# Down pass of a PEER layer on one core: element fetches one beside each row, eight batches, additions from block 8

## The chip, the cores and the metric

One core of a Trainium2 chip. The time is the device time of one execution in microseconds (us); the median of several runs counts.

## The reference

Two trunk layers of a gated-branch decoder over 512 prompt tokens and 8 decode tokens (520 columns, model width 1024). What the change touches is the end of each layer, the retrieval of experts: for each token 8 heads pick 16 of 16384 single-neuron experts, and the layer sums them.

```python
    def one_block(xb):
        q = (xb @ w_query).reshape(PEER_BLOCK, PEER_HEADS, 2, D_KEY_HALF)
        s = jnp.einsum('thpk,hpnk->thpn', q, sub_keys).astype(jnp.float32)
        ...
        g = jax.nn.softmax(best, axis=-1)
        u = expert_u[idx]
        v = expert_v[idx]
        a = jax.nn.gelu(jnp.einsum('td,thkd->thk', xb, u))
        return jnp.einsum('thk,thkd->td', (g * a.astype(jnp.float32)).astype(v.dtype), v)
```

That is: out[token] = sum over its 128 picks of gate x gelu(x . u[pick]) x v[pick].

## The kernel before

The program is written engine by engine, with semaphores; the order on each engine is the order of the code, and nothing is scheduled by a planner. Both layers run through one loop body.

**Up pass.** 128 blocks of experts; for each, TensorE multiplies a tile of `peer_u` with all 520 tokens and ScalarE writes the gelu to `hid`. SyncE stores it for the down pass: columns 0 to 391 in `hidden_dram`, columns 392 to 519 (128 tokens, GT) in `hid_tok`. Meanwhile VectorE works out the picks. For the last 128 tokens it leaves, for each token (a partition) and each of its 128 picks, the index of the row of `peer_v` (`at_v`), the index of the hidden value in `hid_tok` (`at_e`) and the gate (`gate_tok`).

**Down pass.** Two things run beside each other.

- *The first 392 tokens, dense.* For each of 128 blocks SyncE loads a weight tile (`raw`, four slots); when TensorE is through with block b, ScalarE casts the tile of block b + 4 to `w_hi` (line 750) and VectorE subtracts for `w_lo` (line 841); SyncE then loads the next tile into the slot. Groups of four blocks share a hidden tile: ScalarE loads it with its gates (lines 760, 761), VectorE multiplies them (line 1225, in the first block of a group of four), ScalarE casts the high half and VectorE subtracts the low half (line 1232, in the third block of a group) and then signals TensorE (line 1233). TensorE (lines 1565 to 1567) does 24 matmuls of 128x392 for each block, and waits at the first of each group for that signal.
- *The last 128 tokens, by picks.* For each pick k, GpSimd fetches one row of 4 KB of `peer_v` for every token (`gather_row`, line 499, five buffers: row k is issued when row k - 5 has been added) and one hidden value for every token (`gather_hidden`, line 503, 4 bytes for each of 128 partitions). VectorE multiplies hidden values and gates in batches (`weigh`, line 1248) to `coef`, and adds coef x row to `acc_tok` (`add_row`, line 1242; the first at line 1239). The function `adds_at(block)` spreads the 128 additions evenly over the blocks FIRST_ADD to LAST_ADD; in VectorE's program they stand behind the split of that block.

GpSimd fetches the first five rows in the up pass. When all of `hid_tok` is stored it issues 32 elements in one go, then for each further row the row and two elements, until the elements are used up (48 rows), and then rows alone. A batch is 32 picks; `weigh` waits for a semaphore of its own for each batch. An addition stands in VectorE's queue ahead of the split of the next block, so that whatever it waits for holds that up too.

Of the kernel before, what the change touches and what calls it, by code (L numbers as in the profile page):

```python
# [55 lines left out]
PICKS = HEADS * TOPK  # L56
ROWS = 5
# [24 lines left out]
    return l * -(-(PICKS - k % ROWS) // ROWS) + (k // ROWS + 1)  # L82


FIRST_ADD, LAST_ADD = 10, 126


def adds_at(block):

    n = LAST_ADD - FIRST_ADD  # L90

    def by(b):
        return min(max(-(-(b - FIRST_ADD) * PICKS // n), 0), PICKS)

    return range(by(block), by(block + 1))


assert [k for b in range(NBLK) for k in adds_at(b)] == list(range(PICKS))
QUARTER = PICKS // 4

PAR = {}
_at = 0
# [39 lines left out]
def build(nc, stream, x_t, c_t, final_g, ada_params, params, hist_b, hist_c, sub_keys,  # L142
# [7 lines left out]
    with ExitStack() as ctx:  # L150
# [4 lines left out]
        def sem(name):  # L155
            return ctx.enter_context(nc.semaphore(name))
# [152 lines left out]
        at_ready = sem("at_ready")  # L309
        row_in = [sem(f"row_in{s}") for s in range(ROWS)]  # L310
        row_used = sem("row_used")
        elem_in = [sem(f"elem_in{q}") for q in range(4)]
        acc_taken, tok_prod, pm_clear = sem("acc_taken"), sem("tok_prod"), sem("pm_clear")
        down_in = [sem(f"down_in{b}") for b in range(3)]
        gated, ghi_ready, g_ready = sem("gated"), sem("ghi_ready"), sem("g_ready")
# [110 lines left out]
        def _(pool):  # L426
# [16 lines left out]
            with pool.Fori(0, DEPTH) as l:  # L443
# [52 lines left out]
                def gather_row(k):  # L496
                    pool.wait_ge(row_used, l * PICKS + (k + 1))
                    pool.sem_inc(passed, 1)
                    pool.indirect_dma_start(rows[:, k % ROWS, :], None, rows_v, bass.IndirectOffsetOnAxis(ap=at_v[:, k:k + 1], axis=0)  # L499
                                            ).then_inc(row_in[k % ROWS], 16)  # L500

                def gather_hidden(k):
                    pool.indirect_dma_start(hid_pick[:, k:k + 1], None, hid_elems, bass.IndirectOffsetOnAxis(ap=at_e[:, k:k + 1], axis=0)  # L503
                                            ).then_inc(elem_in[k // QUARTER], 16)

                def one_lo(n):
                    pool.wait_ge(one_ready, l * NSUB + (n + 1))
# [12 lines left out]
                for s in range(4):  # L520
                    pool.wait_ge(hid_out[s], (l + 1) * (32 * NBLK // 4) + 1)
                pool.sem_inc(passed, 1)
                for k in range(QUARTER):
                    gather_hidden(k)
                for k in range(ROWS, PICKS):
                    gather_row(k)
                    for e in range(QUARTER + 2 * (k - ROWS), min(QUARTER + 2 * (k - ROWS) + 2, PICKS)):
                        gather_hidden(e)

            pool.wait_ge(early_out, DEPTH * 16 * (2 + BC))  # L530
            pool.wait_ge(late_out, DEPTH * 16 * (1 + BC))
# [302 lines left out]
        def _(dve):  # L834
# [3 lines left out]
            def split(l, m, s):  # L838

                dve.wait_ge(hi_ready, l * NT + m + 1)  # L840
                tt(ring(False, s), raw[:, s], ring(True, s).bitcast(F32), ALU.subtract).then_inc(lo_ready, 1)  # L841
# [49 lines left out]
            with dve.Fori(0, DEPTH) as l:  # L891
# [151 lines left out]
                for b in range(3):  # L1043
                    for step in range(12):
                        n = T_BR + 12 * b + step
                        if not (step < 4 or 6 <= step < 10):
                            q = (step - 4) if step < 6 else step - 8
# [174 lines left out]
                def gate_times_hidden(g):  # L1222
                    hid_of, gate_of = group_in(g)
                    dve.wait_ge(down_in[g % 3], (l * -(-(32 - g % 3) // 3) + g // 3 + 1) * 32)
                    own.link(tt(hid_of.rearrange("p j (b t) -> p j b t", t=GB), hid_of.rearrange("p j (b t) -> p j b t", t=GB),
                                gate_of.rearrange("p b (j t) -> p j b t", t=GB), ALU.mult))
                    dve.sem_inc(gated, 1)

                def gated_lo(g):
                    hi, lo = gated_parts(g)  # L1230
                    dve.wait_ge(ghi_ready, l * 32 + (g + 1))
                    own.link(tt(lo[:, :, :], group_in(g)[0][:, :, :], hi[:, :, :].bitcast(F32), ALU.subtract))
                    dve.sem_inc(g_ready, 1)  # L1233

                def add_row(k):
                    v = rows[:, k % ROWS, :]
                    dve.wait_ge(row_in[k % ROWS], row_turns(l, k) * 16)
                    if k == 0:
                        dve.tensor_scalar(acc_tok[:, :], v, coef[:, 0:1], None, ALU.mult).then_inc(row_used, 1)
                    else:  # L1240
                        dve.wait_ge(row_used, l * PICKS + k + ROWS)
                        dve.scalar_tensor_tensor(out=acc_tok[:, :], in0=v, scalar=coef[:, k:k + 1], in1=acc_tok[:, :],  # L1242
                                                 op0=ALU.mult, op1=ALU.add).then_inc(row_used, 1)

                def weigh(q):
                    a = slice(q * QUARTER, (q + 1) * QUARTER)
                    dve.wait_ge(elem_in[q], (l + 1) * (16 * QUARTER))
                    own.link(tt(coef[:, a], hid_pick[:, a], gate_tok[:, a], ALU.mult))

                for block in range(NBLK):  # L1250
# [17 lines left out]
                for block in range(NBLK):  # L1268
                    g, j = divmod(block, 4)
                    if block + 4 < NBLK:  # L1270
                        split(l, T_ED + 4 + block, j)
                        if j == 0:
                            gate_times_hidden(g + 1)
                        if j == 2:
                            gated_lo(g + 1)
                    for k in adds_at(block):
                        if k % QUARTER == 0:
                            weigh(k // QUARTER)
                        add_row(k)
                    if block % 8 == 7:  # L1280
                        own.restart()
# [405 lines left out]
```

## Time and profile before

| | us |
|---|---|
| median of 3 runs | 4564.91 (4558.14 to 4581.02) |
| the profiled execution | 4564.34 |
| its span, first to last instruction | 4562.6 |
| TensorE busy | 4168.6 (91%) |
| VectorE busy | 2733.0 (60%) |
| ScalarE busy | 1363.0 (30%) |
| GpSimd busy | 1034.2 (23%) |

The down passes are the stretches from 1677 to 2259 and from 3919 to 4522 us of the span. Engines: PE is TensorE, DVE VectorE, ACT ScalarE, POOL GpSimd, SP SyncE; a q behind the name (DVEq) is an instruction of its queue that is not counted as busy, as a semaphore event. The matmuls are pipelined, so the start of one matters more than its duration.

### The profile page before, as it was taken

The page shows a single profiled execution, that of the slowest core. Times are in us where ns is not written, and L with a number is a line of the kernel's source. Part 1 is how long each engine was busy: PE and PEld are TensorE (multiplying, and loading weights), DVE is VectorE, ACT ScalarE, POOL GpSimd, SP SyncE. Part 2 cuts the span into 40 slices and gives each one's busy share as a digit, 9 for nine tenths or more (in the row PEclk, how much of TensorE's full clock was granted, in tenths as well). Part 3 has the DMA queues.
Part 4 walks back from the last instruction along what each step waited for, and adds up shares of the span by engine and source line. Part 5 has one row for each costly group of instructions (what it writes and reads, how often), then busy time and mean ns, then how long its engine had stood idle before and what let it go on. Part 6 is the DMA issues. An engine that isn't in the chain of part 4 may idle for free.

```text
span 4562.6 us, 79318 instructions
## 1 busy us (share of the span) xinstructions
PE 4168.6 (91%) x29440; PEld 3955.0 (87%) x29440; DVE 2733.0 (60%) x4371; ACT 1363.0 (30%) x2001; POOL 1034.2 (23%) x793
## 2 busy tenths in 40 slices
PE   4997998899999999999959889799999999898997
PEld 1786898899999999899838769799999999898997
DVE  1256547966766436677622565488667663376776
ACT  2221223333333332233222113333333333222332
POOL 0045000000122117732200620000002220278321
PEclk8998999999999999999979999899999999999998
DMA  4243221354455568899624432214444455588994
GB/s 141 100 112 102 84 84 56 107 159 136 126 190 176 178 203 285 300 348 350 224 95 126 110 107 79 70 64 147 136 139 142 170 183 199 163 306 293 359 344 156
DMA packets 304236, 781.05 MB, mean 171 GB/s; under 512 B 36352, under 2 KB 159616, under 8 KB 301488
## 3 DMA queue, kind: packets, MB, share of 16 engines
q1 hardware_dynamic: 187344, 483.65, 32.5%
q10 hardware_dynamic: 69600, 154.15, 9.3%
q0 software_dynamic: 47104, 141.00, 9.1%
q8 instruction: 88, 1.44, 0.1%
q14 instruction: 100, 0.82, 0.1%
HBM read 655.79 MB, written 122.88 MB: 171 GB/s over the span
## 4 chain that ended last, share of the span: by engine, by line
PE 69%; DVE 11%; issue 8%; POOL 5%; DMA 3%; ACT 2%; SPq 0%; DVEq 0%; another core or an unknown queue 0%; ACTq 0%; POOLq 0%
PE pg L1317 15%; PE pg L1320 15%; PE pg L1318 15%; PE pm L1352 4%; PE pm L1526 4%; POOL hid_pick L503 4%; DMA raw<-stream 3%; PE pg L1565 2%; PE pm L1567 2%; PE pg L1566 2%; PE pm L1566 2%; PE pg L1567 2%; PE pm L1565 2%; DVE ys L1000 2%; DVE w_lo L841 1%
## 5 line engine op out<-in xcount | busy, mean ns | idle before, releaser
L1317 PE MATMUL pg<-a_hi,w_hi 128*128 128x260 f32 x6400 | 1706.1, 287 | 127.8 <-DVEq L872 40.6
L1318 PE MATMUL pg<-a_lo,w_hi 128*128 128x260 f32 x6400 | 1685.4, 285 | 0.0
L841 DVE TENSOR_TENSOR w_lo<-raw,w_hi 128x1024 fp32r<-128x1024 f32 x688 | 858.9, 1250 | 1294.3 <-ACT w_hi L750 765.1
L1317 PEld LDWEIGHTS pg<-a_hi,w_hi 128*128 128x128 f32 x6400 | 1226.0, 192 | 145.8 <-issue 110.0
L1320 PE MATMUL pg<-a_hi,w_lo 128*128 128x260 f32 x6400 | 1302.1, 285 | 0.0
L1318 PEld LDWEIGHTS pg<-a_lo,w_hi 128*128 128x128 f32 x6400 | 1223.0, 191 | 0.3
L1320 PEld LDWEIGHTS pg<-a_hi,w_lo 128*128 128x128 f32 x6400 | 999.4, 191 | 0.0
L750 ACT CAST w_hi<-raw 128x1024 fp32r<-128x1024 f32 x504 | 529.3, 1050 | 857.9 <-PE pm L1567 647.4
L499 POOL DMA_INDIRECT rows<-stream,at_v x256 | 299.9, 1171 | 853.4 <-issue 457.9
L548 ACT ACTIVATE hid<-pg 128x260 f32<-128x260 f32 x512 | 170.4, 385 | 956.5 <-PE pg L1320 953.1
L509 POOL TENSOR_TENSOR one_j<-one_j,g_lo 128x1024 fp32r<-128x1024 f32 x98 | 185.9, 1897 | 1080.9 <-DVEq L1220 1080.9
L1242 DVE SCALAR_TENSOR_TENSOR acc_tok<-rows,coef,acc_tok 128x1024 f32<-128x1024 f32 x254 | 327.1, 1288 | 96.6 <-DMA rows<-stream,at_v 56.7
L503 POOL DMA_INDIRECT hid_pick<-hid_tok,at_e x256 | 309.5, 1209 | 332.0 <-DMA hid_tok<-hid 254.6
L542 ACT CAST w_hi<-raw 128x1024 fp32r<-128x1024 f32 x184 | 192.4, 1049 | 333.0 <-PE pg L1320 257.6
L1352 PE MATMUL pm<-raw,cond_silu 128*9 128x512 f32 x384 | 191.3, 656 | 91.2 <-DMA raw<-stream 87.6
L1352 PEld LDWEIGHTS pm<-raw,cond_silu 128*9 128x9 f32 x384 | 35.6, 96 | 228.6 <-issue 228.2
L1565 PE MATMUL pg<-h_hi,w_hi 128*128 128x392 f32 x512 | 180.6, 353 | 32.7 <-DVEq L1233 30.0
L1565 PE MATMUL pg<-a_hi,w_hi 128*128 128x392 f32 x512 | 179.9, 351 | 21.7 <-DVEq L1233 21.2
L1526 PE MATMUL pm<-one_j,one_i 128*128 128x128 f32 x1568 | 185.9, 271 | 0.0
L1526 PEld LDWEIGHTS pm<-one_j,one_i 128*128 128x128 f32 x1568 | 183.4, 191 | 0.0
L1566 PE MATMUL pg<-h_lo,w_hi 128*128 128x392 f32 x512 | 178.1, 348 | 0.0
L1567 PE MATMUL pg<-h_hi,w_lo 128*128 128x392 f32 x512 | 177.9, 347 | 0.0
(221 smaller groups left out, 5876.6 us busy)
## 6 DMA issues: line engine op xcount, KB each, us to landing
raw<-stream SPq DMA_DIRECT2D x784, 512.0 KB
hidden_dram<-hid SPq DMA_DIRECT2D x256, 196.0 KB, 3.4
gate_dram<-gate_buf ACTq DMA_DIRECT2D x14, 3584.0 KB, 11.8
hid_in<-hidden_dram ACTq DMA_DIRECT2D x64, 784.0 KB
gate_in<-gate_dram ACTq DMA_DIRECT2D x64, 784.0 KB
hid_tok<-hid SPq DMA_DIRECT2D x256, 64.0 KB, 3.4
rows<-stream,at_v POOLq DMA_INDIRECT x256
hid_pick<-hid_tok,at_e POOLq DMA_INDIRECT x256
```

The costliest lines, as they stand in the source:

```text
L503: pool.indirect_dma_start(hid_pick[:, k:k + 1], None, hid_elems, bass.IndirectOffsetOnAxis(ap=at_e[:, k:k + 1], axis=0)).then_inc(elem_in[ ...
L750: act.copy(ring(True, m % 4), raw[:, m % 4]).then_inc(hi_ready, 1)
L841: tt(ring(False, s), raw[:, s], ring(True, s).bitcast(F32), ALU.subtract).then_inc(lo_ready, 1)
L1242: dve.scalar_tensor_tensor(out=acc_tok[:, :], in0=v, scalar=coef[:, k:k + 1], in1=acc_tok[:, :], op0=ALU.mult, op1=ALU.add).then_inc(row_u ...
L1317: pe.matmul(outs[h], w[0], a[h][0], start=first, stop=False)
L1318: pe.matmul(outs[h], w[0], a[h][1], start=False, stop=False)
L1320: mm = pe.matmul(outs[h], w[1], a[h][0], start=False, stop=last)
L1352: mm = pe.matmul(pm[0:NC, 3, :], cond_silu[:, k, :], raw[:, :, k, :], start=k == 0, stop=k == KC - 1)
L1526: mm = pe.matmul(pm[:, 2 * (n % 2) + t // 4, (t % 4) * P:(t % 4 + 1) * P], one_i[:, n % 2, t, :], one_j[:, n % 2, z, t, :], start=z == 0, ...
L1565: pe.matmul(out, w_hi[:, j, d, :], hi[:, j, :], start=first, stop=False)
L1566: pe.matmul(out, w_hi[:, j, d, :], lo[:, j, :], start=False, stop=False)
L1567: mm = pe.matmul(out, w_lo[:, j, d, :], hi[:, j, :], start=False, stop=last)
```

## The change

Each layer's down pass issues its fetches in another order and adds in another rhythm. 24 elements (AHEAD) go in one go instead of 32. After that, one element follows each row instead of two, for 104 rows instead of 48. The multiplication by the gates comes in eight batches of 16 instead of four of 32, each with a semaphore. The 128 additions are spread over blocks 8 to 126 instead of 10 to 126. What is computed, and how many fetches there are, is the same.

```diff
-FIRST_ADD, LAST_ADD = 10, 126
+FIRST_ADD, LAST_ADD = 8, 126
...
-QUARTER = PICKS // 4
+BATCH = PICKS // 8
+AHEAD = BATCH + BATCH // 2
...
-        elem_in = [sem(f"elem_in{q}") for q in range(4)]
+        elem_in = [sem(f"elem_in{q}") for q in range(PICKS // BATCH)]
...
-                                            ).then_inc(elem_in[k // QUARTER], 16)
+                                            ).then_inc(elem_in[k // BATCH], 16)
...
-                for k in range(QUARTER):
+                for k in range(AHEAD):
                     gather_hidden(k)
                 for k in range(ROWS, PICKS):
                     gather_row(k)
-                    for e in range(QUARTER + 2 * (k - ROWS), min(QUARTER + 2 * (k - ROWS) + 2, PICKS)):
-                        gather_hidden(e)
+                    if AHEAD + k - ROWS < PICKS:
+                        gather_hidden(AHEAD + k - ROWS)
...
                 def weigh(q):
-                    a = slice(q * QUARTER, (q + 1) * QUARTER)
-                    dve.wait_ge(elem_in[q], (l + 1) * (16 * QUARTER))
+                    a = slice(q * BATCH, (q + 1) * BATCH)
+                    dve.wait_ge(elem_in[q], (l + 1) * (16 * BATCH))
                     own.link(tt(coef[:, a], hid_pick[:, a], gate_tok[:, a], ALU.mult))
...
                     for k in adds_at(block):
-                        if k % QUARTER == 0:
-                            weigh(k // QUARTER)
+                        if k % BATCH == 0:
+                            weigh(k // BATCH)
                         add_row(k)
```

GpSimd's queue at the start of the down pass, behind its last work of the up pass, before (a REGISTER_ALU row is the comparison for a wait on a freed row buffer):

```order
225 L503 DMA hid_pick<-hid_tok,at_e 128x1 x32
226 L497 REGISTER_ALU
227 L499 DMA rows<-stream,at_v 128x1024
228 L503 DMA hid_pick<-hid_tok,at_e 128x1 x2
229 L497 REGISTER_ALU
230 L499 DMA rows<-stream,at_v 128x1024
231 L503 DMA hid_pick<-hid_tok,at_e 128x1 x2
```

and now (lines are one further on):

```order
225 L504 DMA hid_pick<-hid_tok,at_e 128x1 x24
226 L498 REGISTER_ALU
227 L500 DMA rows<-stream,at_v 128x1024
228 L504 DMA hid_pick<-hid_tok,at_e 128x1
229 L498 REGISTER_ALU
230 L500 DMA rows<-stream,at_v 128x1024
231 L504 DMA hid_pick<-hid_tok,at_e 128x1
```

Between two rows stands one element fetch where there were two.

VectorE's queue from the split in block 8 on, before (`hid_in` is the hidden tile of a group, `h_hi`, `h_lo`, `a_hi`, `a_lo` its halves):

```order
1227 L841 TENSOR_TENSOR w_lo<-raw,w_hi 128x1024
1228 L1224 ISA
1229 L1225 TENSOR_TENSOR hid_in<-hid_in,gate_in 128x1568
1230 L840 REGISTER_ALU
1231 L841 TENSOR_TENSOR w_lo<-raw,w_hi 128x1024
1232 L840 REGISTER_ALU
1233 L841 TENSOR_TENSOR w_lo<-raw,w_hi 128x1024
1234 L1231 REGISTER_ALU
1235 L1232 TENSOR_TENSOR a_lo<-hid_in,a_hi 128x1568
1236 L1247 REGISTER_ALU
1237 L1248 TENSOR_TENSOR coef<-hid_pick,gate_tok 128x32
```

and now:

```order
1227 L842 TENSOR_TENSOR w_lo<-raw,w_hi 128x1024
1228 L1225 ISA
1229 L1226 TENSOR_TENSOR hid_in<-hid_in,gate_in 128x1568
1230 L1248 REGISTER_ALU
1231 L1249 TENSOR_TENSOR coef<-hid_pick,gate_tok 128x16
1232 L1238 ISA
1233 L1240 TENSOR_SCALAR acc_tok<-rows,coef 128x1024
1234 L1242 ISA
1235 L1243 SCALAR_TENSOR_TENSOR acc_tok<-rows,coef,acc_tok 128x1024
```

The first multiplication by gates moved from behind the low half (block 10, third of its group) to behind the product of hidden tile and gates (block 8, first of its group), and handles 16 columns.

## Rows read from the trace of the kernel before

**Rows 1.** The page: busy us, share of the span and instructions of each engine.
```profile
PE 4168.6 (91%) x29440; PEld 3955.0 (87%) x29440; DVE 2733.0 (60%) x4371; ACT 1363.0 (30%) x2001; POOL 1034.2 (23%) x793
```

**Rows 2.** Timeline (start us, us, engine line op): first and last matmul of both passes.
```profile
1677.28 0.44 PE L1565 MATMUL pg<-h_hi,w_hi 128*128 128x392 f32 x1 [1.33 <-ACTq L550]
...
2258.50 0.33 PE L1567 MATMUL pm<-a_hi,w_lo 128*128 128x392 f32 x1
...
3919.93 0.44 PE L1565 MATMUL pg<-h_hi,w_hi 128*128 128x392 f32 x1 [1.36 <-ACTq L550]
...
4521.61 0.33 PE L1567 MATMUL pm<-a_hi,w_lo 128*128 128x392 f32 x1
```

**Rows 3.** Timeline: ScalarE's casts behind blocks 10, 34, 66, 106; 7, 39, 63.
```profile
1725.44 1.05 ACT L750 CAST w_hi<-raw 128x1024 fp32r<-128x1024 f32 x1 [1.95 <-PE pm L1567]
...
1838.58 1.05 ACT L750 CAST w_hi<-raw 128x1024 fp32r<-128x1024 f32 x1 [1.81 <-PE pm L1567]
...
1995.28 1.05 ACT L750 CAST w_hi<-raw 128x1024 fp32r<-128x1024 f32 x1 [1.81 <-PE pm L1567]
...
2168.14 1.05 ACT L750 CAST w_hi<-raw 128x1024 fp32r<-128x1024 f32 x1 [1.81 <-PE pm L1567]
...
3974.31 1.05 ACT L750 CAST w_hi<-raw 128x1024 fp32r<-128x1024 f32 x1 [3.35 <-remote]
...
4123.22 1.06 ACT L750 CAST w_hi<-raw 128x1024 fp32r<-128x1024 f32 x1 [3.27 <-PE pm L1567]
...
4245.41 1.06 ACT L750 CAST w_hi<-raw 128x1024 fp32r<-128x1024 f32 x1 [3.27 <-PE pm L1567]
```

**Rows 4.** Windows, first pass: length, busy us (x) PE PEld DVE ACT POOL, clock, DMA, GB/s.
```profile
1970.00:2259.00 289.00, 288.84 (x1605) 285.56 (x1603) 220.28 (x172) 90.59 (x81) 75.38 (x68) 1.00 0.87 323
...
1677.00:1970.00 293.00, 271.90 (x1469) 267.68 (x1470) 194.19 (x149) 85.64 (x77) 221.42 (x183) 0.98 0.85 293
```

**Rows 5.** Waits (us, times, longest): of 1677 to 1970, 1970 to 2259, 3919 to 4522.
```profile
DVE acc_tok L1242 <- DMA rows<-stream,at_v: 26.5, 12, 3.8
...
PE pg L1565 <- DVEq L1233: 20.8, 10, 2.9
ACT w_hi L750 <- remote: 17.0, 4, 5.4
...
DVE coef L1248 <- DMA hid_pick<-hid_tok,at_e: 4.8, 1, 4.8
...
POOL rows L499 <- DVE acc_tok L1242: 181.0, 59, 5.7
...
ACT w_hi L750 <- remote: 37.4, 7, 11.7
...
PE pg L1565 <- DVEq L1233: 30.4, 8, 10.5
```

**Rows 6.** Timeline: VectorE's first multiplication; its low half and the matmul behind.
```profile
1734.20 0.19 DVE L1248 TENSOR_TENSOR coef<-hid_pick,gate_tok 128x32 f32<-128x32 f32 x1 [4.75 <-DMA hid_pick<-hid_tok,at_e]
...
2118.49 1.78 DVE L1232 TENSOR_TENSOR h_lo<-hid_in,h_hi 128x1568 fp32r<-128x1568 f32 x1
...
2120.39 0.44 PE L1565 MATMUL pg<-h_hi,w_hi 128*128 128x392 f32 x1
```

**Rows 7.** Windows: 50 us with elements, 50 us without, columns as in rows 4.
```profile
1777.00:1827.00 50.00, 45.92 (x246) 45.07 (x245) 35.41 (x28) 15.77 (x14) 39.94 (x34) 0.97 0.90 313
...
2027.00:2077.00 50.00, 50.00 (x279) 49.43 (x279) 38.93 (x30) 15.42 (x14) 14.08 (x13) 1.00 0.95 353
```

**Rows 8.** Timeline of GpSimd: first and 32nd element of the first pass.
```profile
1685.86 0.98 POOL L503 DMA_INDIRECT hid_pick<-hid_tok,at_e  x1 [127.26 <-DMA hid_tok<-hid]
...
1731.81 0.94 POOL L503 DMA_INDIRECT hid_pick<-hid_tok,at_e  x1 [0.30 <-issue]
```

**Rows 9.** DMA view of 1690 to 1731: GpSimd's queue (packets, MB, share of engines).
```profile
q0 software_dynamic: 933, 0.02, 1.7%
...
hid_pick<-hid_tok,at_e POOLq DMA_INDIRECT x29
```

## Prediction

> **What bounds the kernel now.** I read the page first: TensorE is busy for 91% of the span [rows 1], so the question is which of the other 9% the change can reach. The change touches the down pass alone, which runs once per layer, so I then read the first and the last matmul of the two passes: the first pass runs from 1677.28 to 2258.84 (581.6 us), the second from 3919.93 to 4521.94 (602.0 us) [rows 2]. To know what such a pass takes when nothing is late, I read ScalarE's cast of each weight tile, which runs once per block, right after TensorE is through with the block: from 1995.28 to 2168.14 there are 40 blocks, so 4.321 us for one [rows 3]. 128 of them are 553.1 us. The passes lose 28.5 and 48.9 us against that, 77 us together: more than this the change cannot bring unless it also makes a block cheaper, which it does not try.
>
> The same casts show where the 77 us lie [rows 3]. The cast that ends block 10 of the first pass starts at 1725.44, only 0.5 us late. From there to 1838.58 are 24 blocks: 113.1 us instead of 103.7, a loss of 9.4. To 1995.28 are 32 more: 156.7 instead of 138.3, a loss of 18.4. After that nothing is lost. In the second pass the cast for block 7 starts at 3974.31, 19.7 us late (54.4 us after the start, where 8 blocks take 34.6 and the cast starts at once); the next 32 blocks, to 4123.22, lose 10.6; the next 24, to 4245.41, lose 18.5; then nothing more.
>
> The stretches that lose are those in which GpSimd still fetches single elements. Up to 1970 GpSimd is busy for 221 us with 183 instructions, after it for 75 us with 68, and TensorE runs 1469 matmuls in 293 us before and 1605 in 289 us after [rows 4]. The waits name the chain: TensorE waits for VectorE's event at line 1233 (the low half of the gated hidden tile of the next four blocks) for 20.8 us in ten places of the first pass, and for 30.4 us in the second, one of them 10.5 [rows 5]. VectorE waits in the same stretch for 26.5 us for rows that are fetched by GpSimd. In the quiet half the order is the other way round: GpSimd waits 181.0 us for VectorE to free a row buffer [rows 5]. So in the first half GpSimd's issue rate bounds the additions, VectorE stands with them, and the tile splits that TensorE needs are queued behind the waiting addition on VectorE.
>
> VectorE has no slack at one place: in the quiet half its step at 2118.49 ends at 2120.27, and the first matmul of the next four blocks starts at 2120.39 [rows 6]. Any delay there reaches TensorE almost whole. Over 50 quiet us it is busy for 38.9 [rows 7], so it catches up fast but cannot hide a late row.
>
> **The change, part by part.** *GpSimd's issues beside each row.* In the crowded stretch it issues 34 instructions in 50 us [rows 7], 1.47 us each with the gap. Three for each row (a row and two elements) are 4.41 us. The additions of before want a row each 116 x 4.321 / 128 = 3.92 us: GpSimd falls 0.5 us behind with each row, for the 48 rows that have two elements beside them. That is 24 us; five row buffers cover about four rows (16 us) of it, which is why the row waits come late in the stretch. Now there are two issues for each row, 2.94 us, for 104 rows, against a demand of 118 x 4.321 / 128 = 3.98 us. GpSimd has 1 us to spare for each row and should wait for VectorE all through the pass. What goes with it are the losses of the stretches in which rows are late: 18.4 and 18.5 us, **37 us**.
>
> *The lead of 24 elements instead of 32, batches of 16, the first addition at block 8.* GpSimd starts elements at 1685.86 and starts the 32nd at 1731.81, 1.48 us apart [rows 8]. VectorE multiplies the first batch at 1734.20 after it has waited 4.8 us for elements [rows 5, 6]. Batch 0 now needs 16 elements, issued by 1709.6 and landed some 2 us later; VectorE comes to block 8 two blocks before 1729.4, at 1720.8. No wait is left in the first pass; 24 elements are out by 1721.4, about when the first addition frees a buffer. Later batches are safe: when row k can be issued at all, element 19 + k follows it, so the last element of a batch of 16 is out eight additions ahead of its use. In the second pass VectorE came so late that this wait did not exist. This brings 3.5 us of the 9.4, the part that the blocks right after 1725.44 lose; I take **3 us**. Four more multiplications for each layer at 0.19 us each [rows 6] with about 0.3 us around them are 2 us of VectorE, in a pass in which it idles over a hundred; nothing, as long as none falls ahead of the step without slack, and they stand behind it or a block away (blocks 8, 22, 37, 52, 67, 81, 96, 111).
>
> *More blocks for the additions.* 118 instead of 116: ten blocks with two additions instead of twelve. VectorE's demand falls a little; zero.
>
> *The DMA engines.* An element fetch is cheap for them: 29 of them took 1.7% of 41 us, 0.024 us each [rows 9]. Bounded from above: with 23 elements in 50 us the engines were busy for 0.90 at 313 GB/s, without for 0.95 at 353 [rows 7]; 313 GB/s at the quiet rate would be 0.842, so 23 elements took at most 2.9 us, 0.13 us each. The quiet half has rows at full rate and no elements, at a share of up to 0.95 [rows 7]. Now one element rides beside each row for four fifths of the pass: 0.6 to 3% more, 0.96 to 0.98 in all. It fits, but there is less room for a late transfer.
>
> *Losses with another cause.* 19.7 us at the start of the second pass, before any addition, are not the rows': TensorE waits once for 10.5 us and ScalarE for tiles of the weight stream. I leave them in. The remaining 5.9 + 10.6 = 16.5 us of the crowded stretches lie where ScalarE waited for weight tiles (17.0 us in the first pass, 37.4 in the second [rows 5]). Such waits stand only in the element stretches, never in the quiet halves. If elements cause them, they stay, spread out (there are as many elements beside rows as before, and more); if they come with a VectorE that is behind, they go. Between 0 and 16 us, I take **6 us**.
>
> Sum: 37 + 3 + 6 = 46 us. The profiled execution took 4564.34 us, its span being 4562.6; the median is 4564.91, so both give the same: **4519 us**, 1.0% less.
>
> **The Trainium skill** speaks against small fetches. The row says 0.024 us of the engines' time for an element fetch, 0.13 at the most. The page "DMA: Bandwidth & Descriptors", section "Bandwidth", says that transfers under 64 KB are dominated by descriptors and lists 0.68 us of engine time for 4 KB. By it 104 fetches beside rows would take 71 us of a pass, where the quiet half leaves some 0.28 us beside each of the 104 rows, 29 us: an estimate of 42 us lost per pass. The sum would then be 84 us lost instead of 77, 4571 us, which is the third rival with its own price; the trace disagrees with that price here.
>
> **The rivals.** (1) *Weight tiles late all along.* The fetches that now run beside rows at full rate keep the tile loads late for the whole pass. Priced by the stretches in which they were late: 16.5 us over 56 blocks, 0.29 us a block. Elements are now in flight beside 104 rows, 96 blocks a pass: at that rate 57 us in the two passes, as much as they lost between the start and the catching up, and no gain; at half the rate, with one element for a row instead of two, 28 us and a gain of 29. I put it between, nearer to the half: 4545 us. For it: those waits stand nowhere without elements. Against: the engines are less crowded by elements at any moment. Chance 0.17.
> (2) *The whole loss goes,* start of the second pass too, since 24 and not 32 elements run there in one go: 77 us, 4488; with two thirds of it 4500. Against: the stall falls where whole groups are loaded at once, and that does not change. Chance 0.10.
> (3) *The pass becomes bound by DMA: slower.* The margin of the engines is 0.05 to 0.08 of 3.98 us for each row (busy for 0.95 in the 50 quiet us, less on average); I take 0.28 us. If an element costs c, 208 elements lose (c - 0.28) each, and above c = 0.65 us the loss passes the 77 us there are. The last element before the first multiplication is issued by 1732.75 and used at 1734.20, 1.45 us later [rows 6, 8]; if it held the engines for half of that, c is 0.73, and the passes lose 94 us instead of 77: 4581. The rows bound c: in the crowded 50 us it can't be over (50 - 42.1) / 23 = 0.34 us even if the engines had been full. Chance 0.06.
> (4) *GpSimd's rate was not the reason,* rows come late because 4 KB rows are slow in a crowd: nothing moves, 4560. Against: the quiet half fetches them faster in a fuller crowd. Chance 0.05.
>
> **How the numbers follow.** The forecast has 0.62, from 4500 to 4534 us. The range has to hold 0.8: from 4496 to 4552 it takes in the forecast, most of the first rival and part of the second. A measurement of this kernel can tell about 0.5% (23 us) from no change, so faster means under 4542: the forecast, the second rival and under half of the first, 0.79. Within: the rest of the first and the fourth, 0.15. Slower: the third, 0.06.
>
> **What would show it.** In the profile after: GpSimd's row fetches wait for VectorE all through the pass, not only in its second half; VectorE's wait for rows in the first pass falls from 26.5 us to under 5 and its wait for elements is gone; TensorE's waits for line 1233's event fall from 51 to under 25 us, the rest at places where ScalarE waits for a tile; the passes last 565 and 585 us instead of 582 and 602; the casts are 4.32 us apart from block 10 on. It would be wrong if GpSimd still issues without a pause, if ScalarE's waits for tiles grow beyond the 54 us they have, or if the DMA share stands at 1.0.

## The result and the profile after

| | kernel before | changed kernel |
|---|---|---|
| median of 10 runs | 4561.53 us (4551.99 to 4590.04) | 4491.39 us (4483.90 to 4510.92) |
| ratio, 95% interval | | 0.9843 (0.9817 to 0.9868) |
| profiled execution | 4564.34 us | 4492.24 us |
| its span | 4562.6 us | 4490.0 us |
| first down pass | 581.6 us | 553.2 us |
| second down pass | 602.0 us | 554.2 us |

The change is worth 70 us; I had forecast 46 and a range down to 4496. The two passes gave 28.4 and 47.8 us, 76.2 together, which is all that they lost against 128 blocks of 4.321 us. About 4 us were given back outside: between the passes 1665.4 us went by instead of 1661.1, and the first pass began 0.9 us earlier.

First and last matmuls of the passes (timeline of the changed kernel; start us, us, engine line op), for [rows 2]:

```profile
1676.43 0.44 PE L1566 MATMUL pg<-h_hi,w_hi 128*128 128x392 f32 x1 [1.33 <-ACTq L551]
...
2229.33 0.33 PE L1568 MATMUL pm<-a_hi,w_lo 128*128 128x392 f32 x1
...
3895.08 0.44 PE L1566 MATMUL pg<-h_hi,w_hi 128*128 128x392 f32 x1 [1.33 <-ACTq L551]
...
4448.96 0.33 PE L1568 MATMUL pm<-a_hi,w_lo 128*128 128x392 f32 x1
```

ScalarE's casts of weight tiles in the first pass (same view), for [rows 3]:

```profile
1724.18 1.05 ACT L751 CAST w_hi<-raw 128x1024 fp32r<-128x1024 f32 x1 [1.81 <-issue]
...
1862.45 1.05 ACT L751 CAST w_hi<-raw 128x1024 fp32r<-128x1024 f32 x1 [1.81 <-PE pm L1568]
```

138.27 us for 32 blocks, 4.321 each, from block 10 on: the rate that the kernel before had in its quiet half alone. Stretches of eight blocks are 4.320 or 4.321 through this whole pass. In the second pass the first sixteen blocks lose 1.1 us, the rest nothing.

Waits of the changed kernel from 1677 to 1970 (us in total, times, longest), for the first part of [rows 5]:

```profile
POOL rows L500 <- DVE acc_tok L1243: 66.8, 21, 3.5
...
PEld pg L1566 <- DVEq L1234: 2.5, 14, 0.2
```

VectorE no longer waits for a row or an element; that wait is gone from the view. GpSimd waits for VectorE already in the first half, and TensorE's waits for the low half's event are the 0.2 us that the quiet half always had.

The window from 1777 to 1827 of the changed kernel, for the first of [rows 7]:

```profile
1777.00:1827.00 50.00, 50.00 (x280) 49.47 (x279) 40.48 (x32) 15.85 (x15) 27.77 (x25) 1.00 0.93 345
```

TensorE does 280 matmuls instead of 246, GpSimd 25 instructions instead of 34, and the DMA engines carry 345 GB/s instead of 313.

VectorE's first multiplication (timeline of the changed kernel), for the first of [rows 6]:

```profile
1719.91 0.18 DVE L1249 TENSOR_TENSOR coef<-hid_pick,gate_tok 128x16 f32<-128x16 f32 x1 [0.22 <-issue]
```

It does not wait for elements, where it had waited 4.75 us.

One name in the waits has to be read first, since the prediction read it wrongly. ScalarE's cast for a block waits for two things: that its weight tile is there, and that TensorE raises its event at the end of the block. "ACT w_hi <- remote" looks like the first. In the traces it is the second in every such wait of a cast, 89 in the down passes of all the traces here: the semaphore that ended it is TensorE's, and the tile had landed 8 us or more before the cast. The profile writes "remote" where that event comes more than 1.5 us behind the end of the matmul that raises it. So no weight tile was late anywhere; what was late is TensorE's event. In the second pass of the kernel before, this is the last matmul of block 6 and the cast that waits for its event:

```profile
3954.02 0.53 PE L1567 MATMUL pm<-a_hi,w_lo 128*128 128x392 f32 x1
...
3969.91 1.04 ACT L750 CAST w_hi<-raw 128x1024 fp32r<-128x1024 f32 x1 [11.69 <-remote]
```

The matmul ends at 3954.55, the cast starts 15.4 us later. VectorE's splits stand behind the cast, and TensorE waits 10.5 us for them at 3963.5: this is the loss of 19.7 us. The remote waits of the casts fall from 54.4 us in the two passes to 12.4.

A second thing that the kernel before shows is how slowly GpSimd really went. Its first and its 48th row behind the lead, in the first and in the second pass:

```profile
1736.10 1.33 POOL L499 DMA_INDIRECT rows<-stream,at_v  x1 [3.35 <-DVE acc_tok L1239]
1951.77 1.52 POOL L499 DMA_INDIRECT rows<-stream,at_v  x1 [0.30 <-issue]
...
3995.40 1.33 POOL L499 DMA_INDIRECT rows<-stream,at_v  x1 [24.04 <-DVE acc_tok L1239]
4215.10 1.51 POOL L499 DMA_INDIRECT rows<-stream,at_v  x1 [0.30 <-issue]
```

That is 4.59 and 4.67 us for a row, where the additions want one each 3.92 us, and in between GpSimd never idles for more than the 0.3 us that stand ahead of each of its fetches. Over 47 rows GpSimd falls 31.6 and 35.7 us behind.

### The profile page after: what moved, and what is told of

It reads as the page before. It is cut to its first block, busy times and chain, and to the rows that moved or that the text cites. A ratio compares the mean times of both kernels' runs of the same rounds, so it can differ in the third digit from the quotient of the medians.

```text
span 4490.0 us, 79330 instructions
## 1 busy us (share of the span) xinstructions
PE 4149.6 (92%) x29440; PEld 3940.2 (88%) x29440; DVE 2735.9 (61%) x4379; ACT 1364.1 (30%) x2001; POOL 1006.4 (22%) x793
## 4 chain that ended last, share of the span: by engine, by line
PE 81%; DVE 11%; DMA 3%; issue 2%; ACT 2%; SPq 0%; DVEq 0%; ACTq 0%
PE pg L1318 15%; PE pg L1321 15%; PE pg L1319 15%; PE pm L1353 4%; PE pg L1566 4%; PE pm L1567 4%; PE pg L1567 4%; PE pg L1568 4%; PE pm L1568 4%; PE pm L1566 4%; PE pm L1527 4%; DMA raw<-stream 3%; DVE ys L1001 2%; DVE w_lo L842 1%; DVE pick_i L1125 1%
## 5 line engine op out<-in xcount | busy, mean ns | idle before, releaser
L500 POOL DMA_INDIRECT rows<-stream,at_v x256 | 279.6, 1092 | 806.6 <-issue 464.3
L1567 PE MATMUL pm<-h_lo,w_hi 128*128 128x392 f32 x512 | 175.1, 342 | 0.0
L1567 PE MATMUL pm<-a_lo,w_hi 128*128 128x392 f32 x512 | 175.0, 342 | 0.0
## 6 DMA issues: line engine op xcount, KB each, us to landing
gate_dram<-gate_buf ACTq DMA_DIRECT2D x14, 3584.0 KB, 11.8
```

Source lines behind the costliest of these rows:

```text
L1567: pe.matmul(out, w_hi[:, j, d, :], lo[:, j, :], start=False, stop=False)
```

## The experiments

Each kernel was timed beside the kernel before on the same chip. The chips differ: the kernel before took 4561.5, 4621.9, 4563.9 and 4623.9 us in the four comparisons, so ratios are to be compared, or losses within the passes; times that an expectation names are times of the first chip. **Loss** is the time of a cast of ScalarE behind the first matmul of its pass, less 4.321 us for each block done and 0.1 us. "Start" is the loss at block 7, "end" the loss at the last cast, first and second pass, from each kernel's profiled run.

| kernel | median us | ratio (95%) | start | end |
|---|---|---|---|---|
| before | 4561.5 | | 0.3, 19.7 | 28.4, 48.9 |
| changed | 4491.4 | 0.984 (0.982 to 0.987) | 0.1, 0.1 | 0.1, 1.1 |
| e1 two beside a row | 4605.5 | 0.996 (0.993 to 0.999) | 15.4, 18.0 | 60.2, 68.3 |
| e2 spacing alone | 4535.3 | 0.980 (0.973 to 0.987) | 19.9, 20.5 | 21.7, 26.3 |
| e3 GpSimd slowed | 4593.3 | 0.994 (0.991 to 0.997) | 10.0, 6.8 | 46.6, 39.2 |
| e4 additions slow first | 4547.8 | 0.983 (0.976 to 0.990) | 26.7, 20.5 | 36.1, 28.6 |
| e5 changed again | 4504.6 | 0.986 (0.983 to 0.989) | 17.6, 2.0 | 17.5, 2.0 |
| e6 lead paced | 4498.4 | 0.984 (0.981 to 0.987) | 1.1, 0.1 | 3.2, 3.7 |
| e7 lead of 64 | 4541.7 | 0.992 (0.988 to 0.996) | 2.1, 1.3 | 44.9, 38.0 |
| e8 no elements | 4491.5 | 0.983 (0.980 to 0.986) | 0.0, 0.1 | 0.0, 0.9 |
| e9 lead paced, short | 4491.3 | 0.972 (0.969 to 0.976) | 0.2, 0.1 | 0.4, 0.2 |
| e10 changed, third time | 4513.4 | 0.977 (0.973 to 0.981) | 7.3, 17.3 | 4.1, 17.2 |
| e11 lead of 64, plain | 4493.1 | 0.973 (0.968 to 0.977) | 0.3, 0.1 | 2.5, 0.1 |
| e12 rows late alone | 4504.7 | 0.975 (0.971 to 0.980) | 0.2, 0.1 | 11.8, 10.9 |

e1 to e4 ran on one chip, e5 to e8 on a second, e9 to e12 on a third. A few tenths more or less in a loss mean nothing, since the cast can stand behind another step of ScalarE; where an "end" is smaller than its "start" (e10), the cast at block 7 was late by itself and TensorE lost only the end.

**e1, two elements beside a row.** The changed kernel with one edit:

```diff
-                    if AHEAD + k - ROWS < PICKS:
-                        gather_hidden(AHEAD + k - ROWS)
+                    for e in range(AHEAD + 2 * (k - ROWS), min(AHEAD + 2 * (k - ROWS) + 2, PICKS)):
+                        gather_hidden(e)
```

> The changed kernel (24 elements first, eight batches, additions from block 8), but with two elements beside each row again, until they are used up. If GpSimd's issue rate is the cause, GpSimd needs 4.41 us for a row where 3.98 are wanted, over 52 rows: VectorE waits for rows again, 20 us or more a pass, and the time goes back to 4530 to 4565 us. If the earlier start, the shorter lead or the small batches brought the gain, it stays at 4490.

The gain is nearly gone (0.996), so start block, lead and small batches are not what brought it. But the reason I gave is not the one that the trace shows. Waits from 1712 to 1960, behind the first blocks of the first pass:

```profile
ACT w_hi L751 <- remote: 92.3, 16, 13.3
...
DVE w_lo L842 <- issue: 47.7, 14, 12.4
...
PE pg L1566 <- DVEq L1234: 12.0, 4, 7.7
PE pg L1566 <- issue: 9.9, 5, 5.2
```

The waits of VectorE for rows don't stand in this view at all: no row was late. ScalarE stood for TensorE's late events for 92 us (up to 13 at a time), VectorE and TensorE stood with nothing to wait for that the profile shows ("issue"), even between matmuls of one block. The passes lost 45 and 50 us behind their first blocks with no late row.

**e2, spacing alone.**

```diff
-FIRST_ADD, LAST_ADD = 8, 126
+FIRST_ADD, LAST_ADD = 10, 126
...
-AHEAD = BATCH + BATCH // 2
+AHEAD = 2 * BATCH
```

> One element beside each row and batches of 16 as in the changed kernel, but a lead of 32 elements and the first addition at block 10, as before. If the spacing of the fetches is the cause, 4488 to 4500 us, with casts 4.32 us apart all through; lead and start block are worth 0 to 4 us. If the shorter burst took away the loss at the start of the second pass, that loss (some 20 us) is back in the trace, and the time is near 4510.

Behind the first eight blocks it loses 1.8 and 5.8 us, 5.1 of the latter at block 8 already, as the end of the same stall: one element beside each row is enough there, whatever the start block. The first eight blocks lose 19.9 and 20.5 us, as the kernel before did in its second pass, and in both passes here; the time is 25 us over the one named for this case. The chip may have a part in that: e4, with the same run of 32, loses as much on it.

**e3, GpSimd slowed by a memset.** (`spare` is a tile of 128x1200 that nothing reads; the diffs leave out its allocation over memory of the up pass and a wait ahead of the elements until that is free.)

```diff
                     if AHEAD + k - ROWS < PICKS:
                         gather_hidden(AHEAD + k - ROWS)
+                    if k < ROWS + 48:
+                        own.link(pool.memset(spare[:, :], 0.0))
```

> The changed kernel with a memset on GpSimd, of a tile nobody reads, behind the element of the first 48 further rows: GpSimd is as slow for each row as before (about 4.3 us), while the DMA engines get one element for each row only. Theory A, late weight tiles are an echo of VectorE standing for rows: rows come late and ScalarE's waits for tiles (the releaser 'remote' in the waits) are back, 15 us or more in a pass; time 4520 to 4565. Theory B, dense element traffic delays the tiles: rows come late, tiles do not (under 5 us of 'remote'), and the time is 4515 to 4540.

Waits from 1715 to 2030:

```profile
DVE acc_tok L1249 <- DMA rows<-stream,at_v: 49.0, 24, 4.7
...
PE pg L1572 <- DVEq L1240: 24.2, 10, 4.1
...
ACT w_hi L757 <- remote: 21.1, 3, 10.3
```

Rows were late, and the passes lost 37 and 32 us behind the first blocks. Of the waits that both theories took for late tiles, 21 us stand in this view, 15 of them before 1724, and 2.1 in the whole second pass. So late rows do cost time with hardly a late event of TensorE, and theory A, in which one is the echo of the other, falls. Theory B falls in its own terms too, as there were no tiles to be late. GpSimd issued its 48 rows 4.82 us apart here, not 4.3, against a demand of 3.98: it fell 39 us behind in each pass.

**e4, the fetches of before with additions that are slow first.** In `adds_at`, 52 picks over 58 blocks and 76 over the other 58:

```diff
-    n = LAST_ADD - FIRST_ADD
+    n, half, picks = LAST_ADD - FIRST_ADD, 58, 52
...
     def by(b):
-        return min(max(-(-(b - FIRST_ADD) * PICKS // n), 0), PICKS)
+        if b - FIRST_ADD < half:
+            return max(-(-(b - FIRST_ADD) * picks // half), 0)
+        return min(picks + -(-(b - FIRST_ADD - half) * (PICKS - picks) // (n - half)), PICKS)
```

> The kernel before with its fetches untouched (32 first, two beside a row, batches of 32), but 52 additions over the first 58 blocks (4.82 us each, slower than GpSimd's 4.41) and 76 over the other 58 (3.30 us each). Rows are not wanted faster than GpSimd issues them, while element traffic is as dense as before. Theory A: no row waits and no late tiles in the first half, 4490 to 4505 us if the second half can carry 1.31 rows a block (some 365 GB/s; more if it can't). Theory B: ScalarE's waits for tiles stay in the first half, some 10 us of TensorE's time a pass, and the time is 4505 to 4525.

0.983: with fetches as before, only asked for at GpSimd's own rate, most of the loss behind the first blocks is gone (9.4 and 8.1 us left, 5.1 of the latter at block 8 already, where the kernel before had lost 28 and 29 on its chip), and no row was late. ScalarE still waited 68 us for late events of TensorE in the first pass (10 times, up to 18.7), start included. The denser second half (76 rows in 58 blocks) lost nothing: blocks stood at 4.32 us. GpSimd gets pauses here, in which it waits for VectorE; in e1 it got few. That made me look at unbroken runs of fetches.

**e5, the changed kernel again.**

> The changed kernel once more, beside the next three, to see its second trace. If the spacing alone took away the losses at the start of the passes, both passes last 553 to 555 us again and the ratio to the kernel before is 0.984. If the start loss belongs to a chip or a run, some 7 to 20 us of it stand in the first eight blocks, with the later blocks at 4.32 us.

The ratio is 0.986, with 17.6 us lost in the first eight blocks of the first pass, where the profiled run of the changed kernel had lost none; nothing behind them. What spacing had not touched, the run of 24 elements at the start, still costs, by chance and by chip.

**e6, the lead paced.**

```diff
-FIRST_ADD, LAST_ADD = 8, 126
+FIRST_ADD, LAST_ADD = 14, 126
...
                 for k in range(AHEAD):
                     gather_hidden(k)
+                    own.link(pool.memset(spare[:, :], 0.0))
```

> The changed kernel with a memset of 1.1 us behind each of the 24 leading elements (3.1 us for each instead of 1.4) and the first addition at block 14. If the unbroken run of single-element fetches delays the tile loads at the start of a pass, the loss of the first eight blocks falls to under 5 us. If the group loads at the start are its cause, it is as large as in the changed kernel of the same chip.

The elements stand 2.8 and 2.9 us apart (3.1 expected, 1.3 to 1.5 in e5) and start when they did. The first eight blocks lose 1.1 and 0.1 us. The group loads at the start are the same as in e5, so they alone do not cause the loss. 2.2 and 3.6 us go in blocks 24 to 31, behind the late start of the additions.

**e7, 64 elements in one go.**

```diff
-FIRST_ADD, LAST_ADD = 8, 126
+FIRST_ADD, LAST_ADD = 20, 126
...
-AHEAD = BATCH + BATCH // 2
+AHEAD = 4 * BATCH
```

> The changed kernel with 64 elements in one go and the first addition at block 20, so that no addition waits for them. If an unbroken run of element fetches slows the other transfers, the first 20 blocks of each pass lose clearly more than with 24 (20 to 50 us a pass), and the kernel is no faster than the one before. If not, it is within 5 us of the changed kernel.

The median is 37 us over the changed kernel beside it, and the runs spread from 4499.59 to 4605.16; the profiled one is among the three longest of ten (4574.24 us), so its losses of 43 and 37 us behind block 7 are above those of the median. Without those three the median is 4537.8, still 33 us over. It is 0.8% faster than the kernel before, against what I had expected. How it comes about is plainest here. ScalarE's casts, GpSimd's fetches and the last matmul of block 11 in the first pass (timelines):

```profile
1721.55 1.05 ACT L751 CAST w_hi<-raw 128x1024 fp32r<-128x1024 f32 x1 [6.23 <-remote]
1731.47 1.05 ACT L751 CAST w_hi<-raw 128x1024 fp32r<-128x1024 f32 x1 [8.87 <-remote]
...
1740.67 0.48 PE L1568 MATMUL pm<-h_hi,w_lo 128*128 128x392 f32 x1 [0.67 <-issue]
...
1745.63 1.04 ACT L751 CAST w_hi<-raw 128x1024 fp32r<-128x1024 f32 x1 [11.71 <-remote]
1777.93 1.05 ACT L751 CAST w_hi<-raw 128x1024 fp32r<-128x1024 f32 x1 [31.25 <-remote]
...
1771.99 0.94 POOL L504 DMA_INDIRECT hid_pick<-hid_tok,at_e  x1 [0.30 <-issue]
1819.53 1.33 POOL L500 DMA_INDIRECT rows<-stream,at_v  x1 [46.60 <-DVE acc_tok L1240]
```

The wait before each cast grows, 6, 9, 12, 31 us, and ends 5 us behind the last element of the run. The last one is the wait for block 11, whose last matmul had ended at 1741.15, 36.8 us before. From 1749.75 on TensorE has the operands of block 12 and works on it, but one matmul at a time, where undisturbed ones start 0.18 us apart:

```profile
1765.28 0.49 PE L1568 MATMUL pm<-a_hi,w_lo 128*128 128x392 f32 x1 [2.31 <-issue]
1767.38 0.49 PE L1566 MATMUL pm<-a_hi,w_hi 128*128 128x392 f32 x1 [1.61 <-issue]
1770.18 0.49 PE L1567 MATMUL pm<-a_lo,w_hi 128*128 128x392 f32 x1 [2.31 <-issue]
```

A tile load that SyncE issues in the middle of this is not slowed. It is issued at 1748.16, and its packets run from 1749.15 to 1751.04:

```profile
1748.16 0.33 SPq L372 DMA_DIRECT2D raw<-stream  x1
```

The machine as a whole is nearly idle (window of 32 us inside, and one behind; length, PE PEld DVE ACT POOL, clock, DMA share, GB/s):

```profile
1745.00:1777.00 32.00, 10.42 (x26) 7.55 (x27) 2.93 (x2) 1.04 (x1) 21.53 (x22) 0.55 0.07 17
1778.00:1810.00 32.00, 32.00 (x172) 31.59 (x172) 16.51 (x12) 12.08 (x11) 0.00 (x0) 0.96 0.68 232
```

A DMA share of 0.07 while ScalarE waits: no shortage of bandwidth holds anything up. TensorE is busy for 10.4 of the 32 us, and its granted clock is 0.55. The two levels of the clock are 0.5 (1.2 GHz) and 1.0 (2.4 GHz), so it had the lower one for most of that window.

The 19.7 us at the start of the second pass of the kernel before have the same form: the event for block 6 let the cast start at 3969.91, and this is GpSimd's 32nd element:

```profile
3970.42 0.94 POOL L503 DMA_INDIRECT hid_pick<-hid_tok,at_e  x1 [0.30 <-issue]
```

The wait ends as the run does.

**e8, no element fetches.** The hidden values of the last 128 tokens are left out of this kernel; their coefficients are products of gates alone.

```diff
-                for k in range(AHEAD):
-                    gather_hidden(k)
...
-                    if AHEAD + k - ROWS < PICKS:
-                        gather_hidden(AHEAD + k - ROWS)
...
-                    dve.wait_ge(elem_in[q], (l + 1) * (16 * BATCH))
-                    own.link(tt(coef[:, a], hid_pick[:, a], gate_tok[:, a], ALU.mult))
+                    own.link(tt(coef[:, a], gate_tok[:, a], gate_tok[:, a], ALU.mult))
```

> The changed kernel without any element fetch (the hidden values of the last 128 tokens are left out: their coefficients are products of gates alone). If element traffic is what delays tiles and instructions, start loss, ScalarE's waits named remote and the long issue waits are gone, and both passes last 553 us on any chip. If the start loss stays, it is not the elements'.

Nothing is lost (0.0 and 0.9 us), and the four runs lie within 2.7 us. The waits of the first pass, 1675 to 2230, of this kernel:

```profile
ACT w_hi L747 <- issue: 4.7, 1, 4.7
DVE w_lo L838 <- issue: 3.3, 2, 2.0
```

and of the changed kernel, same stretch:

```profile
ACT w_hi L751 <- issue: 36.9, 16, 3.4
DVE w_lo L842 <- issue: 28.5, 17, 3.3
```

So even the spaced elements make ScalarE and VectorE stand for 65 us instead of 8, in waits that no semaphore explains. They cost nothing there; each is short, 3.4 us at most.

**e9, the lead paced, short.** As e6 with `spare` of 128x600 and the first addition at block 12 (FIRST_ADD = 12).

> The changed kernel with a short memset (about 0.6 us, some 2.6 us for each element) behind each of the 24 leading elements and the first addition at block 12. If the unbroken run at the start is what is left of the loss, both passes lose under 4 us each and the time is 4490 to 4500, 0 to 15 us under the changed kernel beside it, with less spread from run to run.

**e10, the changed kernel a third time.**

> The changed kernel a third time, to compare the one before it in this list against on one chip. Ratio to the kernel before 0.983 to 0.988; a start loss of 0 to 20 us in each pass, nothing lost from block 8 on.

On one chip e9 takes 4491.3 us (4482.85 to 4492.89) and the changed kernel 4513.4 (4502.49 to 4520.13), 0.5% more, and the runs do not overlap; 22 us are more than the 15 that I had named, and e10's ratio of 0.977 lies below its range. The leading elements start at the same time in both (1686.1 and 1684.7, 3903.7 and 3904.7) and stand 2.1 and 2.2 us apart in e9 (2.6 expected) against 1.5 and 1.3 in e10. The later first addition of e9 is not what saves the start, since e10 loses its time before block 8, ahead of any addition. e9 loses 0.4 and 0.2 us in its passes and is the best kernel that computes everything. On its chip it takes what the kernel without elements takes on another. The one late event of TensorE that ScalarE waits for in its first pass costs nothing:

```profile
ACT w_hi L756 <- remote: 5.3, 1, 5.3
```

**e11, 64 plain fetches in one go.** As e7, but the hidden values of the first 64 picks come from fixed places instead of the picked ones:

```diff
-                for k in range(AHEAD):
-                    gather_hidden(k)
+                for k in range(AHEAD):
+                    pool.dma_start(hid_pick[:, k:k + 1], hid_tok[:, k, 0:1], allow_slow_non_contiguous=True).then_inc(elem_in[k // BATCH], 16)
```

> The run of 64 single-element fetches once more, but as plain transfers of one float for each partition from fixed places, not by index (the hidden values of the first 64 picks are not the wanted ones). If small packets in an unbroken run from GpSimd are what delays the others, blocks 8 to 16 lose 20 us or more a pass, as with 64 indexed fetches. If it takes the indexed form, the first 16 blocks lose under 5 us.

Start 0.3 and 0.1 us, end 2.5 and 0.1. The window of 30 us at the start of the first pass, of e7:

```profile
1690.00:1720.00 30.00, 29.10 (x163) 28.61 (x162) 13.68 (x10) 9.12 (x9) 23.76 (x21) 1.00 0.77 256
```

and of this kernel, with GpSimd's queue (DMA view of 1690 to 1750: packets, MB, share; then the issue line):

```profile
1690.00:1720.00 30.00, 29.83 (x167) 29.35 (x166) 13.68 (x10) 10.16 (x9) 30.00 (x58) 1.00 0.88 276
...
q0 software_dynamic: 2048, 0.04, 2.6%
...
hid_pick<-hid_tok POOLq DMA_DIRECT2D x63, 0.5 KB, 5.0
```

The fetches are as small and come more than twice as fast (58 in 30 us, against 21 indexed ones in e7), 32 packets each like the indexed ones, and TensorE works through. They are over after 33 us, where e7's run lasts 86; but 24 indexed ones last 31 and 34 us too and cost up to 17 us a pass on the same chip (e10). So it is neither small packets nor an unbroken run as such: it takes the indexed form. One thing changed with the form, where the values lie in memory: in regular places here, scattered ones there. The two were not told apart.

**e12, rows late alone.** As e8 (coefficients are products of gates alone), with `spare` of 128x2400 set behind each of the first 48 further rows.

> No element fetches at all (as in the kernel without elements, coefficients are products of gates alone), and GpSimd slowed by a memset of 2.2 us beside each of the first 48 further rows, to 4.4 us for a row. What this loses is the price of late rows alone. By my prediction it is 18 us a pass, in the stretch where VectorE waits for rows, and no late tiles; if it loses over 30 us a pass, late rows explain what the kernel before lost after its first blocks; if under 8, element traffic does.

Waits of the first pass:

```profile
DVE acc_tok L1245 <- DMA rows<-stream,at_v: 25.4, 14, 3.5
PE pg L1567 <- DVEq L1236: 9.2, 7, 2.2
```

As much waiting for rows as in the kernel before (26.5 us), and no late event of TensorE in a cast's waits: 11.8 and 10.9 us lost, nearly all between blocks 32 and 64. Late rows cost time by themselves. But this is not their price in the kernel before, as GpSimd is faster here: first and 48th row of the first pass, 4.34 us apart, against 4.59 there, at a demand of 3.98 us:

```profile
1718.05 1.34 POOL L501 DMA_INDIRECT rows<-stream,at_v  x1 [164.03 <-DVE acc_tok L1242]
...
1921.93 1.73 POOL L501 DMA_INDIRECT rows<-stream,at_v  x1 [0.89 <-POOL spare L530]
```

Take how far GpSimd falls behind the demand over 47 rows, and what the pass loses behind block 7:

| kernel | behind, us | lost, us |
|---|---|---|
| e12 | 16.7, 17.7 | 11.6, 10.8 |
| before | 31.6, 35.7 | 28.1, 29.2 |
| e3 | 39.2, 39.5 | 36.6, 32.4 |

In all six passes the loss is what GpSimd falls behind less 3 to 7 us (the five row buffers cover some of it). So, by this estimate, GpSimd's issue rate accounts for the whole 57 us that the kernel before lost behind its first eight blocks, and late events there seem to have cost nothing on top. No run takes them away from the kernel before and leaves its pace, so this stays an estimate.

## Why the prediction was wrong

- *The bound and the size of what can be had* held: 77 us, 4.321 us a block, and the place of each loss. With 46 us forecast and 76 measured in the passes, 30 us are missing from the sum.
- *GpSimd's issues beside each row, 37 us.* The mechanism is right (e12, e3) and the term too small. I took 4.41 us a row and 24 us behind in a pass, of which the buffers cover 16; that leaves 8, and I set 18.4 and 18.5 from the casts beside it without asking why they differ. The rows came 4.59 and 4.67 us apart, 32 and 36 us behind, and that accounts for the 57 us lost behind the first eight blocks, the stretches that I gave to late tiles included.
- *Lead, batches, start block, 3 us.* The wait for elements went as worked out: the first multiplication started at 1719.91 with no wait for elements. e2 does without the shorter lead and the earlier start behind block 7.
- *"Losses with another cause": this step failed.* I left in the 19.7 us at the start of the second pass, and 10.5 of the 16.5 us around waits marked remote, since I read these waits as late weight tiles, which the change would bring no sooner or only in part. No tile was late. The 16.5 us were GpSimd's rate, as above. The 19.7 us came from the run of indexed fetches itself: while GpSimd issues them without a pause, TensorE's event at the end of a block comes up to 15.4 us late (block 6). Without elements this is gone (e8), with the lead paced too (e6, e9), with a longer run it grows (e7), and with two beside each row it comes back between rows (e1). The sign was in hand, that such waits stood only where elements were fetched; I let it speak for the first rival alone.
- *Luck.* That the 19.7 us went in this result is in part luck: the changed kernel keeps a run of 24, and it lost 17.5 + 2.0 and 4.1 + 17.2 us on two other chips, as the kernel before, with its run of 32, lost 0.3 us at the start of one pass and 19.7 at that of the other. The rest is not luck: behind the first blocks none of the three profiled runs of the changed kernel lost more than 1 us in a pass.
- *The DMA engines.* The price of an element in engine time was right and beside the point. The share was 0.92 from 1712 to 1960 with spaced elements (first row, the changed kernel) as without any (second, e8):

```profile
1712.00:1960.00 248.00, 248.00 (x1379) 245.43 (x1379) 192.59 (x152) 79.85 (x72) 143.81 (x128) 1.00 0.92 339
```

```profile
1712.00:1960.00 248.00, 248.00 (x1380) 245.44 (x1379) 192.56 (x152) 79.63 (x71) 68.74 (x61) 1.00 0.92 340
```

  The rule of the Trainium skill that I weighed, that small transfers are dominated by their descriptors (page "DMA: Bandwidth & Descriptors", section "Bandwidth"), would have made the spaced fetches a loss; here they cost no measurable time, and e11 has 64 plain ones of 0.5 KB in a row at hardly any (2.5 and 0.1 us in the passes).
- *The rivals.* The second, that the whole loss goes, came true in this result (4488 forecast, 4491 measured); I gave it 0.10, with the shorter run as its reason, which is the right one in part: on two other chips the run of 24 still cost time, as said. So the median of 4491 holds for chips or runs in which that run of fetches does no harm. The first rival (waits marked remote all along the pass) fell: behind block 15 the changed kernel lost nothing in six passes. The third and fourth fell.
- *The range* ended at 4496 because the second rival was cut off at its edge. Its bound should have been the unlosing pass, 4488, as nothing excluded it.

## What to carry to other kernels

Before a wait is read as late data, find the event that ended it: here it was another engine's event and not the load that the name suggested. Look for which stretches a kind of wait is absent from, not only for where it stands: that pointed at the cause here before any experiment. Take an engine's pace from first to last issue over the whole stretch, not from a window of it (4.59 and 4.67 us a row instead of 4.41). Don't issue indexed fetches in a long unbroken run while others work; one beside each larger fetch, or a short filler between them, cost 0 to 4 us in a pass. And give a queue that feeds another engine a demand below its own issue rate: slowing the additions (e4) gained nearly as much as spacing the fetches.

## What the runs showed of the hardware that I had not expected

A run of indexed fetches of single elements from GpSimd (1.25 us apart at best) holds up other engines without using the DMA engines: 7% share and 17 GB/s in e7. Two things come late. The first is TensorE's event at the end of a block: the cast that waits for it starts up to 15.4 us behind the end of the block's last matmul in the kernel before and 37 us in e7, against 2.5 us at most without elements (e8). The second is work that waits for nothing the profile shows: in e7 TensorE starts matmuls of one block up to 2.8 us apart instead of 0.18, and VectorE and ScalarE have such waits too. Loads are not held up: one issued in the middle of e7's worst wait had all its packets through 2.9 us later. When it begins varies: with 64 fetches the first eight blocks lost 2.1 and 1.3 us and the next eight 43 and 35, while a run of 24 lost 17.6 us in the first eight (e5). Whether it strikes varies from run to run (64 fetches: 4499.59 to 4605.16 us) and by chip: the kernel before takes 4562 to 4564 in two comparisons and 4622 to 4624 in the two others, while the kernel without elements, the paced one and the one with plain fetches take 4491 to 4493, one of them on the chip with 4564 and two on the one with 4624. Plain fetches of the same size in the same run do not do it. What in the indexed form does it, or whether the scattered places do, and why events and instructions are late, was not tried and stays open; nor was it tried whether a long run of indexed rows of 4 KB does the same.
